# First projection of a transformer stack: x and the first weights in smaller pieces, worked by blocks of 128 features

**Profiler page.** The page is one execution under the profiler, slowest core; times in us unless marked ns, Lnnn a source line. Parts: engine busy times, 40 slices in busy tenths (PEclk is TensorE's granted clock), DMA queues, the critical chain, the costliest instruction groups (busy, mean ns, idle before and its releaser), DMA issues.

```text
span 2350.9 us, 29202 instructions
## 1 busy us (share of the span) xinstructions
PE 2336.7 (99%) x11658; PEld 1969.5 (84%) x11658; DVE 1701.3 (72%) x1503; ACT 1412.9 (60%) x1372; POOL 36.0 (2%) x23
## 2 busy tenths in 40 slices
PE   9999999999999999999999999999999999999998
PEld 7788888888788888888888888888889988888997
DVE  7655545856999898989898999876466556547654
ACT  5544443665777777777777777765645445664543
POOL 1000000001000000000000000000010000001000
PEclk9999999999999999999999999999999999999999
DMA  8454555434999999999999999955344554534552
GB/s 298 147 185 173 198 190 185 162 126 181 352 359 371 352 357 379 362 355 368 368 371 357 355 368 365 370 206 181 123 149 175 196 182 181 192 108 170 190 187 107
DMA packets 82037, 587.90 MB, mean 250 GB/s; under 512 B 9280, under 2 KB 9424, under 8 KB 11376
## 3 DMA queue, kind: packets, MB, share of 16 engines
q1 hardware_dynamic: 81040, 582.11, 67.1%
q0 software_dynamic: 864, 3.93, 0.5%
HBM read 584.94 MB, written 1.05 MB: 249 GB/s over the span
## 4 chain that ended last, share of the span: by engine, by line
PE 95%; DVE 3%; ACT 1%; issue 0%; DMA 0%; SPq 0%; DVEq 0%; ACTq 0%
PE Y L1875 14%; PE Y L1877 14%; PE Y L1876 14%; PE U L1875 13%; PE U L1877 13%; PE U L1876 13%; PE Y L2193 2%; PE T L2232 1%; DVE w_lo L1146 1%; PE T L2494 1%; PE T L2090 1%; PE T L2089 1%; PE T L2088 1%; PE U L2090 1%; PE U L2089 1%; PE U L2088 1%
## 5 line engine op out<-in xcount | busy, mean ns | idle before, releaser
L1146 DVE TENSOR_TENSOR w_lo<-raw,w_hi 128x2048 fp32r<-128x2048 f32 x211 | 482.3, 2290 | 241.7 <-ACT w_hi L729 241.6
L729 ACT ACTIVATE w_hi<-raw 128x2048 fp32r<-128x2048 f32 x214 | 409.6, 1920 | 261.9 <-PE Y L1877 107.4
L1637 DVE TENSOR_TENSOR w_lo<-arena,w_hi 128x2048 fp32r<-128x2048 f32 x192 | 437.8, 2292 | 50.4 <-ACT w_hi L1001 50.2
L1875 PE MATMUL U<-w_hi,x_hi 128*128 128x512 f32 x1120 | 438.9, 392 | 1.3 <-DVE w_lo L1146 0.5
L1877 PE MATMUL U<-w_lo,x_hi 128*128 128x512 f32 x1120 | 436.1, 389 | 0.0
L1876 PE MATMUL U<-w_hi,x_lo 128*128 128x512 f32 x1120 | 436.0, 389 | 0.0
L1001 ACT ACTIVATE w_hi<-arena 128x2048 fp32r<-128x2048 f32 x192 | 368.2, 1918 | 111.1 <-PE U L1877 69.5
L1875 PE MATMUL Y<-w_hi,t_hi 128*128 128x512 f32 x1000 | 396.8, 397 | 0.5 <-DVE w_lo L1637 0.5
L1877 PE MATMUL Y<-w_lo,t_hi 128*128 128x512 f32 x1000 | 390.1, 390 | 0.0
L1876 PE MATMUL Y<-w_hi,t_lo 128*128 128x512 f32 x1000 | 389.6, 390 | 0.0
L1637 DVE TENSOR_TENSOR w_lo<-raw,w_hi 128x2048 fp32r<-128x2048 f32 x144 | 329.1, 2291 | 39.9 <-ACT w_hi L1001 39.7
(11 more groups left out here) (307 smaller groups left out, 2719.4 us busy)
## 6 DMA issues: line engine op xcount, KB each, us to landing
arena<-in_w_expert SPq DMA_DIRECT2D x192, 1024.0 KB, 6.8
raw<-in_w_expert SPq DMA_DIRECT2D x144, 1024.0 KB, 6.7
raw<-in_w_layer SPq DMA_DIRECT2D x126, 1024.0 KB, 4.8
raw<-in_w_first SPq DMA_DIRECT2D x88, 1024.0 KB, 4.8
arena<-in_mem SPq DMA_DIRECT2D x2, 1024.0 KB, 5.0
arena<-in_gv POOLq DMA_DIRECT2D x1, 1536.0 KB, 10.8
h<-in_x SPq DMA_DIRECT2D x2, 512.0 KB, 5.6
raw<-in_w_first SPq DMA_DIRECT2D x2, 512.0 KB, 5.7
```

The source lines that it names most:

```text
L729: act.activation(w_hi[:, s, :], raw[:, s, :], ACT.Copy).then_inc(hi_ready, 1)
L1146: dve.tensor_tensor(w_lo[:, s, :], raw[:, s, :], w_hi[:, s, :].bitcast(F32), ALU.subtract).then_inc(lo_ready, 1)
L1637: dve.tensor_tensor(w_lo[:, s, :], e_raw(k), w_hi[:, s, :].bitcast(F32), ALU.subtract).then_inc(e_lo, 1)
L1875: pe.matmul(acc, a_hi, b_hi, start=first, stop=False)
```

**Starting point.**

| what | value |
|---|---|
| median of 3 runs | 2353.38 us (2352.85 to 2354.56) |
| the profiled execution | 2353.99 us |
| its span | 2350.9 us |
| instructions | 29202 |
| PE, DVE, ACT busy | 99%, 72%, 60% |
| HBM read | 584.94 MB, 249 GB/s over the span |
| chain that ended last | PE 95%, DVE 3%, ACT 1% |

**Computes.**

```python
def mixer_a(x, w_in, v_norm_g, w_spatial, b_spatial, w_out):
    uv = jax.nn.gelu(x @ w_in, approximate=False)
    u, v = jnp.split(uv, 2, axis=-1)
    v = rms_norm(v, v_norm_g)
    ...
h = h + mixer_a(rms_norm(h, a_norm_g[i]), a_w_in[i], ...)
```

**Patch.** The first projection's chunk 0 goes by blocks of 128 input features (kc) for both tiles of tokens. Units 0 and 1 are loaded in quarters on SP's queue. x is loaded in four pieces, two tiles by two halves of the features, and these, the identity and `sml` are issued by ACT. A turned bank now holds two features' blocks for both tiles, so `x_hi` and `x_lo` are written 128 x 256 at a time, each followed by its quarter of the weights. PE turns the second half of the features behind the third block. Of the matmuls on zeros, 6 and 4 stay of 9, 12 and 2. The declarations of semaphores are left out of the diff.

```diff
-NOT_SPLIT = ("wsT", "sp", "fT", "kT", "qT", "qT2", "kT2")
+NOT_SPLIT = ("nA", "wsT", "sp", "fT", "kT", "qT", "qT2", "kT2")
...
+        def quarter(q):
+            return slice(q * BANK, (q + 1) * BANK)
...
         def _(sp):
-            sp.dma_start(ident, cst_d[:, C_ID:C_ID + P]).then_inc(s_const, 16)
-            sp.dma_start(sml[:, :], sml_d).then_inc(s_const, 16)
-            sp.dma_start(h[:, 0, :], x[0, 0:P, :]).then_inc(s_x[0], 16)
-            half = slice(0, UNIT // 2)
-            sp.dma_start(raw[:, 0, half], w_first[0, :, half]).then_inc(s_half, 16)
-            half = slice(UNIT // 2, UNIT)
-            sp.dma_start(raw[:, 0, half], w_first[0, :, half]).then_inc(loaded[0], 16)
-            for u in range(1, N_FIRST):
-                if u == 1:
-                    sp.dma_start(h[:, 1, :], x[0, P:S, :]).then_inc(s_x[1], 16)
+            for u in range(2):
+                for q in range(4):
+                    landed = s_part[3 * u + q] if q < 3 else loaded[u]
+                    sp.dma_start(raw[:, u, quarter(q)], w_first[u, :, quarter(q)]).then_inc(landed, 16)
+            for u in range(2, N_FIRST):
                 if u >= RING:
                     sp.wait_ge(lo_ready, u + 1 - RING)
                 sp.dma_start(raw[:, unit_slot(u), :], w_first[u]).then_inc(loaded[unit_slot(u)], 16)
...
-            act.wait_ge(s_const, 32)
+            act.dma_start(ident, cst_d[:, C_ID:C_ID + P]).then_inc(s_const, 16)
+            for u, halves in ((0, s_x), (1, s_xb)):
+                for t in range(NT):
+                    c = slice(u * BANK, (u + 1) * BANK)
+                    act.dma_start(h[:, t, c], x[0, t * P:(t + 1) * P, c]).then_inc(halves[t], 16)
+                if u == 0:
+                    act.dma_start(sml[:, :], sml_d).then_inc(s_sml, 16)
+            act.wait_ge(s_sml, 16)
             act.activation(sd[:, 0:1], sml[:, 0:1], ACT.Copy)
-            split_rows("nA", x_hi, gains(G_A), groups=2)
-            for n, (landed, signal) in enumerate(((s_half, half_hi), (loaded[0], hi_ready))):
-                half = slice(n * UNIT // 2, (n + 1) * UNIT // 2)
-                act.wait_ge(landed, 16)
-                act.activation(w_hi[:, 0, half], raw[:, 0, half], ACT.Copy).then_inc(signal, 1)
-            split_rows("nA", x_hi, gains(G_A), start=2)
-            hi(1)
+            for kc in range(KC):
+                u, q = kc // 4, kc % 4
+                act.wait_ge(t_filled, filled(("nA", 2 * u + kc % 2)))
+                if q >= 2:
+                    act.wait_ge(na_lo, 2 * u + q - 1)
+                act.activation(x_hi[:, kc, :], T[:, kc % 2, q // 2 * S:(q // 2 + 1) * S], ACT.Copy,
+                               scale=sml[:, G_A + kc:G_A + kc + 1]).then_inc(na_hi, 1)
+                act.wait_ge(s_part[3 * u + q] if q < 3 else loaded[u], 16)
+                act.activation(w_hi[:, u, quarter(q)], raw[:, u, quarter(q)], ACT.Copy)\
+                    .then_inc(part_hi if q < 3 else hi_ready, 1)
             at[0] = 2
             ahead(("av", 0, 0))
             root("A", NT)
...
-            dve.wait_ge(s_const, 32)
-            split_rows("nA", x_hi, x_lo, gains(G_A), groups=2)
-            for n, (rounded, signal) in enumerate(((half_hi, half_lo), (hi_ready, lo_ready))):
-                half = slice(n * UNIT // 2, (n + 1) * UNIT // 2)
-                dve.wait_ge(rounded, 1)
-                dve.tensor_tensor(w_lo[:, 0, half], raw[:, 0, half], w_hi[:, 0, half].bitcast(F32),
-                                  ALU.subtract).then_inc(signal, 1)
-            split_rows("nA", x_hi, x_lo, gains(G_A), start=2)
-            lo(1)
+            dve.wait_ge(s_sml, 16)
+            for kc in range(KC):
+                u, q = kc // 4, kc % 4
+                dve.wait_ge(na_hi, kc + 1)
+                dve.scalar_tensor_tensor(x_lo[:, kc, :], T[:, kc % 2, q // 2 * S:(q // 2 + 1) * S],
+                                         sml[:, G_A + kc:G_A + kc + 1], x_hi[:, kc, :].bitcast(F32),
+                                         ALU.mult, ALU.subtract).then_inc(na_lo if q < 2 else t_done, 1)
+                dve.wait_ge(*((part_hi, 3 * u + q + 1) if q < 3 else (hi_ready, u + 1)))
+                dve.tensor_tensor(w_lo[:, u, quarter(q)], raw[:, u, quarter(q)], w_hi[:, u, quarter(q)].bitcast(F32),
+                                  ALU.subtract).then_inc(part_lo if q < 3 else lo_ready, 1)
             at[0] = 2
             ahead(("av", 0, 0))
+            dve.wait_ge(s_const, 16)
             for t in range(NT):
                 dve.wait_ge(s_x[t], 16)
+                dve.wait_ge(s_xb[t], 16)
             row_scale(h, "A")
...
+            def turn_x(groups):
+                for g in groups:
+                    bank = fill(("nA", g))
+                    for i in range(2):
+                        for t in range(NT):
+                            if g == 0 and i == 0:
+                                pe.wait_ge(s_x[t], 16)
+                            if g == 2 and i == 0:
+                                pe.wait_ge(s_xb[t], 16)
+                            c = (4 * (g // 2) + g % 2 + 2 * i) * P
+                            last = pe.transpose(bank[:, i * S + t * P:i * S + (t + 1) * P], h[:, t, c:c + P], ident)
+                    last.then_inc(t_filled, 1)
+
             pe.wait_ge(s_warm, 1)
-            keep_warm(9)
-            pe.wait_ge(s_const, 32)
-            x_rows = lambda t: pe.wait_ge(s_x[t], 16)
-            turn_first("nA", h, x_rows)
-            keep_warm(12)
-            x_rows(1)
-            turn_rows("nA", h, start=2)
-            keep_warm(2)
+            keep_warm(6)
+            pe.wait_ge(s_const, 16)
+            turn_x(range(2))
+            keep_warm(4)
             for c in range(NA):
                 if c == 0:
-                    for hf in range(2):
+                    for kc in range(KC):
+                        u, q = kc // 4, kc % 4
+                        if kc == 3:
+                            turn_x(range(2, 4))
+                        pe.wait_ge(*((na_lo, 2 * u + q + 1) if q < 2 else (t_done, filled(("nA", 2 * u + q - 2)))))
+                        pe.wait_ge(*((part_lo, 3 * u + q + 1) if q < 3 else (lo_ready, u + 1)))
                         for t in range(NT):
-                            start = (hf, t) == (0, 0)
-                            if start:
-                                pe.wait_ge(half_lo, 1)
-                            elif t == 0:
-                                pe.wait_ge(lo_ready, used(("av", 0, hf)))
-                            pe.wait_ge(t_done, filled(("nA", 2 * t + hf)))
-                            last = up_tile(("av", 0), hf, t, pair(0), x_hi, x_lo, in_halves=start)
-                        last.then_inc(unit_used, 1)
+                            tok = slice(t * P, (t + 1) * P)
+                            last = products(pair(0)[t], x_hi[:, kc, tok], x_lo[:, kc, tok],
+                                            w_hi[:, u, quarter(q)], w_lo[:, u, quarter(q)], kc == 0, kc == KC - 1)
+                        if q == 3:
+                            last.then_inc(unit_used, 1)
                 else:
                     project(("av", c), c, x_hi, x_lo)
```

More of the change, by code:

```diff
@@ L401, in program @@
         s_const = sem("s_const")
+        s_sml = sem("s_sml")
         s_x = [sem(f"s_x{t}") for t in range(NT)]
@@ L404, in program @@
         s_warm = sem("s_warm")
-        s_half = sem("s_half")
-        half_hi = sem("half_hi")
-        half_lo = sem("half_lo")
+        s_xb = [sem(f"s_xb{t}") for t in range(NT)]
+        s_part = [sem(f"s_part{i}") for i in range(6)]
+        part_hi = sem("part_hi")
+        part_lo = sem("part_lo")
+        na_hi = sem("na_hi")
+        na_lo = sem("na_lo")
         s_mask = sem("s_mask")
@@ L1909, in h_tile, with up_tile @@
                 return lambda t: pe.wait_ge(h_done, h_no(stage, t, l))
-            def up_tile(key, hf, t, banks, a_hi, a_lo, in_halves=False, rest=None):
+            def up_tile(key, hf, t, banks, a_hi, a_lo, rest=None):
                 s = unit_slot(UNITS[(*key, hf)])
                 for q in range(4):
-                    if in_halves and q == 2:
-                        pe.wait_ge(lo_ready, 1)
                     if rest is not None and q == 2:
```

**Outcome.** About level: a run takes 0.21% more time than it did.

The changed kernel takes **2358.55 us** (median of 20 runs, 2356.01 to 2359.54) against 2353.31 for the kernel before (20 runs, 2352.46 to 2354.70): a ratio of 1.0021, 95% interval 1.0015 to 1.0027, or 5.2 us slower. The forecast was 2355.2, with 2358.5 as its upper end; the median lies 0.05 above that end. The profiled execution took 2358.34 with a span of 2356.5, 5.6 above the span before. (As a time it is only 4.35 above the profiled execution of before, since 1.8 us stand around this span and 3.1 around that one. The medians decide.)

The account below looks back on a forecast made before the run. PE was taken to bound the kernel. Unit 3 1.35 us later (4.3 lost, 2.6 and 0.4 won) plus 0.5 for the low clock made 1.85, giving a median of 2355.2 us; range 2351.5 to 2358.5.

Parts of the forecast that it names:

- What bounds the kernel: Whole kernel: PE is busy 2336.7 of 2350.9 us, with no slack after the change's first 30 us or so.
- fixed place: First product of unit 3 (chunk 1, second half) on PE, at 28.10 us before the change.
- The turn in the middle: Chunk 0: PE turns x's second half behind block 2, at t0+6.7 for 0.95 us; DVE idles from 5.5 to 8.0.
- what is late next: Units 2 and 3: PE waits 0.6 and 2.5 us on lo(2), row sums, hi(3), lo(3); unit 3 comes 1.35 later.
- t0: Time at which PE's transposes of x start; forecast 6.2 us.
- When x is there: Start of the kernel: at equal shares of the queues 1180 kB must move, so transposes start at 6.2 us; bounds 4.4 and 7.2.
- Rival C: Start: x comes late, by the overhang or dear issues on ACT; t0 7.2, 2.85 us later, 2356.2; chance 0.15.
- Rival B: Blocks 0 to 2: PE's clock stays low for all 18 products; 4.95 us later, 2358.3; chance 0.14.
- D: Start: first product no earlier than 11.39 us, because a wait taken as met isn't; 2357.8; chance 0.03.
- First four blocks: Chunk 0's start: x_hi(0) starts at t0+0.66, PE's first product at t0+2.6 = 8.8 us, 2.6 earlier than before.
- Clock: First blocks on PE: 2 or 3 products at the lower level, 0.43 each in place of 0.23, costing 0.5 us.
- A: Start to unit 3: x is early (2352.9) or DVE does not decide (2351.4); chance 0.13.

Follow-up runs that it names:

- e2: Changed kernel with the squares of the row sums moved from behind lo(2) into DVE's rest between blocks 3 and 4; 2355.06 us.
- e3: Changed kernel with PE turning the second half of x one block earlier, behind block 1; 2356.01 us.
- e8: Changed kernel with both e2's squares in the gap and e3's earlier turn; 2354.38 us.
- e7: Changed kernel with SyncE issuing no weights until the left halves of x have landed; 2358.12 us in one run.
- e6: Kernel before, with only its first four issues (identity, `sml`, both tiles of x) moved to ScalarE's queue; 2359.56 us.
- e12: Changed kernel with each quarter of unit 0 issued as two transfers of 256 columns, so SyncE's rows are 1 KB; 2356.65 us.
- e1: Changed kernel with ten matmuls on zeros filling PE's wait between units 2 and 3; 2357.29 us.
- e4: Changed kernel with everything issued on SyncE: identity, left halves of x and `sml` before unit 0, right halves before unit 1; 2355.83 us.
- e5: Changed kernel with squares in the gap, the turn one block earlier, and x at the head of SyncE's queue, `sml` second; 2353.16 us.

**Why the prediction was right or wrong.**

**What bounds the kernel: right.** The difference arises between x's landing and unit 4, at the fixed place that was chosen. PE has no slack there, and the medians follow unit 4 in all thirteen kernels.

**The turn in the middle and what is late next: right, to 0.1 us.** From the second turn to unit 3 the forecast has 16.55 (t0+6.7 to t0+23.25); measured are 16.45. PE waits 0.25 before block 4 (0.25 forecast), 0.40 before unit 2 (0.6) and 2.41 before unit 3 (2.5), released by `w_lo`; DVE rests 3.05 (2.5 forecast, and 0.5 by which the first products were slow). ACT's new wait for na_lo cost nothing (its eight steps of a half follow each other, 8.85 to 12.48), and neither did SP's and POOL's moved issues: hi(4) follows at 31.98 without a wait. e2, e3 and e8 show that it is this chain: each of its parts, taken away, gives its time back.

**When x is there: the first failed term.** The step "At equal shares 1180 kB must move" put t0 at 6.2; it was 7.96, beyond the upper bound of 7.2. Equal were the packets, not the bytes: beside 0.68 MB of ScalarE's, 1.14 MB of weights had moved by 8.0. e7 shows that ScalarE's queue itself is not slow, e6 and e12 that the share goes by packets. That is 1.76 us, of which an estimated 0.2 is not the share: by 8.0 both queues together had moved 1.82 MB, the one queue of before 1.91. Rival C had the direction and a part of the size (t0 at 7.2), but for another reason, the overhang within one queue or dear issues. Two of the prediction's signs of being wrong came: transposes behind 7 us, as it said for C, and the second turn behind 15 us (15.44), which it had put down to B or D and which the late x brought.

**First four blocks.** The first product came at t0+2.88 instead of 2.6; `sml`, fourth in ScalarE's queue, landed at 8.74 and held x_hi(0) to t0+0.89 instead of 0.66, a wait that the forecast did not name. It was not what PE waited for in this execution: w_lo(0) was over at 10.55, t0+2.59, and PE came to the first product at 10.84 without a wait, from the four matmuls on zeros, which ran 0.43 apart from 8.98 on. So these 0.28 too belong to the clock. In e1, where the four ran at the upper level, PE waited 1.00 for w_lo(0), and x_hi(0) had waited for `sml` there.

**Clock: the second failed term.** "2 or 3 products, 0.5 us" was right for the start: three products from 10.84 cost 0.46. But the forecast looked for the lower level only there. It had the wait of 2.5 before unit 3 in the sum and did not ask what the clock does behind it: unit 3 took 7.17 instead of 5.44, **1.73 us more**, and e1 gives it back by filling the wait. Rival B's total, 4.95, is near to the measured 5.24 by its amount only: it had 18 slow products in blocks 0 to 2, where three came, and no late x.

**The sum.** At unit 4: 1.85 forecast, 1.76 for x, 0.18 for what lies between t0 and unit 3 (the first product 0.28 later, the rest 0.1 shorter) and 1.73 for the clock behind unit 3's wait make 5.52, which is the measured shift by construction; e1, e4, e7 and e12 test the two large terms. The median rose by 5.24, 0.3 less. The sign and the chain behind the second turn were as forecast, the size was not: x's landing and the second low clock were missed, and that the result lies at the very end of the range is luck, since that end was drawn from rival B; the case of a loss that can be measured had a chance of 0.13, nearly all of it for rival B's place. Rivals A and D fell: DVE does decide, and the first product is earlier than before, though by 0.55 only.

Still open is which rests bring the clock down. It fell behind the rest of 2.4 us before unit 3 in four kernels (after, e4, e7, e12), and did not behind 1.95 in e3 and 1.53 in e5 at the same place, nor behind 3.03 ahead of the first product in e7. At the start, rests of 1.43 and 0.92 left it up in e1, which has the changed kernel's own start, and 0.46 and 0.97 were followed by the lower level in e12. So the length alone does not decide; no run was made for what else does.

**What to carry to other kernels.**

What is needed first should stand alone at the head of the transfers: a second queue takes turns with it packet by packet, so large rows beside it delay it most, and small ones least. A step moved down in PE's stream moves every feeder's chain behind it, and an engine that works in order then rests in the middle and is late at the end: put work that is due later into that rest. A wait in a PE-bound kernel has to be priced twice: by its length, and by a lower clock that can follow it.

**What was not expected of the hardware.**

- Two hardware queues moved nearly the same number of packets in the same time in three kernels, at different sizes: 621 and 584, 357 and 370, 676 and 678, with ScalarE's share of the bytes at 37, 25 and 61%.
- Behind a rest of 2.41 PE's products ran 0.43 apart for some 3.4 us (32.23 to 35.58); behind one of 3.03, at the start of e7, they ran 0.23 apart from the second on.
- A VectorE operation on 128x2 stood 1.5 us behind a GpSimd memset that touches one partition.
- In the changed kernel ScalarE's last two issues took 1.75 together; in e7 (weights held back) and e12 (weights in rows of 1 KB) 0.94.
